# Second mixer: output projection in seven products, its sums placed around the attention, two late reciprocals in halves

**Profile.** One profiled execution on the slowest core, in us unless ns is written; L12 is line 12 of the kernel. 1 busy time (PEld: TensorE's weight loads), 2 busy tenths in 40 slices (PEclk: granted clock), 3 DMA queues, 4 the chain that ended last, 5 costly groups with the idle time before them and its releaser, 6 DMA issues. The chain is left out here.

```text
span 2747.2 us, 30445 instructions
## 1 busy us (share of the span) xinstructions
PE 2647.1 (96%) x11884; PEld 2030.1 (74%) x11884; DVE 1423.5 (52%) x2302; ACT 573.0 (21%) x1074; POOL 934.3 (34%) x766
## 2 busy tenths in 40 slices
PE   8999999999999999999999899999997689999999
PEld 7888888888568888886644556888643544888888
DVE  6444412588746544423498634555562842655521
ACT  2000000332201010002245532222203411222200
POOL 5545331431424444340000223443020833344441
PEclk9999999999999999999999999999998899999999
DMA  7455422221124545421121011223322222222221
GB/s 236 163 169 164 135 84 77 77 76 49 60 64 138 178 161 176 138 85 51 59 64 62 16 47 62 92 92 93 112 50 84 75 81 77 74 81 92 87 86 58
DMA packets 248410, 262.90 MB, mean 96 GB/s; under 512 B 31864, under 2 KB 232908, under 8 KB 248140
## 3 DMA queue, kind: packets, MB, share of 16 engines
q1 hardware_dynamic: 232620, 206.77, 24.0%
q10 hardware_dynamic: 15648, 54.18, 5.8%
HBM read 253.97 MB, written 6.29 MB: 95 GB/s over the span
## 5 line engine op out<-in xcount | busy, mean ns | idle before, releaser
L637 PE MATMUL ps<-hT,ring 128*128 128x256 f32 x2816 | 653.7, 380 | 3.3 <-DVE hT L982 1.2
L637 PEld LDWEIGHTS ps<-hT,ring 128*128 128x128 f32 x2816 | 534.5, 190 | 80.3 <-issue 3.6
L637 PE MATMUL ps<-phase,ring 128*128 128x256 f32 x2112 | 498.6, 379 | 0.5 <-DVE act_t L713 0.4
L565 POOL TENSOR_TENSOR ring<-ring 128x512 f32<-128x512 f32 (+1 forms) x124 | 158.8, 1281 | 924.9 <-DMA ring<-in_ffn_w 442.7
L637 PEld LDWEIGHTS ps<-phase,ring 128*128 128x128 f32 x2112 | 400.4, 190 | 55.2 <-DVE act_t L713 0.8
L693 PE MATMUL ps<-phase,ring 128*128 128x256 f32 x1848 | 400.6, 379 | 1.0 <-issue 1.0
L693 PEld LDWEIGHTS ps<-phase,ring 128*128 128x128 f32 x1848 | 350.6, 190 | 48.8 <-issue 1.4
L719 DVE TENSOR_TENSOR act_t<-u,ps 128x256 f32<-128x256 f32 x176 | 73.4, 421 | 234.3 <-PE ps L637 234.1
L568 POOL TENSOR_TENSOR ring<-ring 128x512 f32<-128x512 f32 (+1 forms) x124 | 191.0, 1540 | 0.0
L570 POOL TENSOR_TENSOR ring<-ring 128x512 f32<-128x512 f32 (+1 forms) x124 | 178.6, 1440 | 0.0
L567 POOL TENSOR_TENSOR ring<-ring 128x512 f32<-128x512 f32 (+1 forms) x124 | 156.7, 1264 | 9.7
(11 more groups left out here) (369 smaller groups left out, 3377.8 us busy)
## 6 DMA issues: line engine op xcount, KB each, us to landing
ring<-in_ffn_w SPq DMA_DIRECT2D x60, 1024.0 KB, 5.4
ring<-in_ffn_w_up SPq DMA_DIRECT2D x44, 1024.0 KB, 5.1
phase<-in_ada_w ACTq DMA_DIRECT2D x64, 512.0 KB, 4.2
ring<-in_w_in SPq DMA_DIRECT2D x19, 1024.0 KB, 5.2
sq<-in_ada_w ACTq DMA_DIRECT2D x32, 512.0 KB, 4.3
ring<-in_attn_w_in SPq DMA_DIRECT2D x14, 1024.0 KB, 5.1
ring<-in_ffn_w_down SPq DMA_DIRECT2D x8, 1408.0 KB, 6.4
ring<-in_ssm_w_glu SPq DMA_DIRECT2D x8, 1024.0 KB, 6.7
```

The lines of the kernel that those rows point to most:

```text
L565: pool.tensor_tensor(s1, a21, a22, ALU.add).then_inc(combined, 1)
L637: mm = pe.matmul(ps[:, 4 * w + bank_of[name], 0:HALF], left[:, c], right[name](c), start=(opens and c == 0), stop=(c == KC // 2 - 1), skip ...
```

**Starting point.**

| what | value |
|---|---|
| median of 3 runs | 2746.49 us (2742.24 to 2750.93) |
| the profiled execution's own time | 2749.03 us |
| its span | 2747.2 us |
| granted clock over the span | 0.979 |
| busy, share of the span: PE, DVE, POOL, ACT | 96%, 52%, 34%, 21% |
| attention's steps, by the small reciprocals of VectorE | 1521.5 to 1610.1 us |
| granted clock 1519 to 1560 us, 1560 to 1615 us | 0.91 to 0.92, 1.00 |
| output projection of the second mixer, first matmul to first norm matmul | 1614.71 to 1671.35 us |
| output projection of the first mixer, the same | 797.22 to 847.19 us |
| a 128x256 token sum of the first mixer on VectorE | 0.42 us |

**Task.**

```python
def dsa_attention(h, positions, w_in, q_gain, k_gain, w_out):
    ...
    q = rope(rms_norm_2(q, q_gain), positions)
    k = rope(rms_norm_2(k, k_gain), positions)
    ...
        s = jnp.einsum('bqhd,bqkhd->bqhk', qb.astype(jnp.float32), kg.astype(jnp.float32)) * HEAD_DIM_2 ** -0.5
        s = jnp.where(valid[:, :, None, :], s, NEG)
        p = jax.nn.softmax(s, axis=-1)
        o = jnp.einsum('bqhk,bqkhd->bqhd', p.astype(v.dtype), vg)
    ...
    return out @ w_out          # (512 x 1024) @ (1024 x 1024)
...
        x = x + g_m * y
        h = rms_norm_2(x, norm_ffn[i]) * (1.0 + sc_f) + sh_f
```

**Modification.** The output projection of the second mixer becomes four groups of seven products (the first mixer's function, called with other operands), each product four matmuls of 256 columns. GpSimd makes its sixteen weight sums (128x512) after its last scaling of the attention. VectorE makes the sixteen token sums (128x256) for it: ten of them one to a step at the head of steps 24 to 33 of the attention, six after its last copy; they need three new buffers, which lie over tables that are no longer read. The two late head norms of steps 3 and 7 become six pieces: half a reciprocal in steps 3 and 5 and the product in step 7, and the same in 9, 11 and 13. ScalarE copies the first product of each group and squares the finished tiles between. The slots of the output weights are given back after seven products each.

```diff
--- before.py
+++ after.py
@@ -181,7 +181,7 @@
 COMBINED0 = running([4 * (FC + (3 * (KC // 2) if k in STRASSEN_DOWN else 0)) for k in range(4)])
 G_MIXED0 = running([4 * NP if k in STRASSEN_DOWN else 0 for k in range(4)])
 M1_SLOTS, M1_TILES = 3 + 6 + 8 + 2 + 3 + 4, 12 + 7 * 6 + 7 * 8 + 4 + 16 + 7 * 4
-M2_SLOTS, M2_TILES = 2 + 1 + 3 + 8 + 1 + 4, 4 + 1 + 1 + 12 + 16 + 4 + 8
+M2_SLOTS, M2_TILES = 2 + 1 + 3 + 8 + 1 + 4, 4 + 1 + 1 + 12 + 16 + 4 + 7 * 4
 SSM_SLOTS, SSM_TILES = 8, 16
 _order = [("ffn0", FFN_SLOTS[0], FFN_TILES[0]), ("mix1", M1_SLOTS, M1_TILES), ("ffn1", FFN_SLOTS[1], FFN_TILES[1]),
           ("mix2", M2_SLOTS, M2_TILES), ("ffn2", FFN_SLOTS[2], FFN_TILES[2]), ("ssm", SSM_SLOTS, SSM_TILES),
@@ -247,7 +247,7 @@
     put(n, e + 4)
     n, e = n + 1, e + 4
     for s in range(4):
-        put(n + s, e + 2 * s + 2)
+        put(n + s, e + 7 * s + 7)
     n, e = SLOT0["ssm"], TILE0["ssm"]
     for b in range(4):
         put(n + 2 * b, e + 4 * b + 3)
@@ -1152,15 +1152,19 @@
 
             return 0 if q % 2 else 4
 
-        def out_mix_dve(dve, at, c, b11, b12, b21, b22, t1, t2, t4):
+        def out_mix_dve(dve, at, c, b11, b12, b21, b22, t1, t2, t4, steps=range(4)):
 
             i = 4 * (KC // 2 * at + c)
-            dve.tensor_tensor(t1, b12, b11, ALU.subtract).then_inc(o_mixed, 1)
-            dve.wait_ge(o_mixed, i + T1_AT)
-            dve.tensor_tensor(t2, b22, t1, ALU.subtract).then_inc(o_mixed, 1)
-            dve.tensor_tensor(b12, b22, b12, ALU.subtract).then_inc(o_mixed, 1)
-            dve.wait_ge(o_mixed, i + T2_AT)
-            dve.tensor_tensor(t4, b21, t2, ALU.subtract).then_inc(o_mixed, 1)
+            if 0 in steps:
+                dve.tensor_tensor(t1, b12, b11, ALU.subtract).then_inc(o_mixed, 1)
+            if 1 in steps:
+                dve.wait_ge(o_mixed, i + T1_AT)
+                dve.tensor_tensor(t2, b22, t1, ALU.subtract).then_inc(o_mixed, 1)
+            if 2 in steps:
+                dve.tensor_tensor(b12, b22, b12, ALU.subtract).then_inc(o_mixed, 1)
+            if 3 in steps:
+                dve.wait_ge(o_mixed, i + T2_AT)
+                dve.tensor_tensor(t4, b21, t2, ALU.subtract).then_inc(o_mixed, 1)
 
         def outputs_pe(pe, at, n0, x0, right, first):
 
@@ -1838,7 +1842,17 @@
         mx2 = r2.take(6)
         nm2 = r2.take(6)
         sum2 = r2.take(6)
+        r_gained = r2.at
         gained = [r2.take(T) for _ in range(4)]
+        out_mix2 = phase[:, r_gained:r_gained + 3 * (KC // 2) * HALF].rearrange("p (s c t) -> p s c t", s=3, c=KC // 2)
+        assert r_gained + 3 * (KC // 2) * HALF <= 24576
+
+        def heads_right(name, c):
+
+            return {"P1": qk2[:, c, 0:HALF], "P2": qk2[:, KC // 2 + c, 0:HALF],
+                    "P3": qk2[:, KC // 2 + c, HALF:], "P4": out_mix2[:, 2, c], "P5": out_mix2[:, 0, c],
+                    "P6": out_mix2[:, 1, c], "P7": qk2[:, c, HALF:]}[name]
+
         e2, n2 = TILE0["mix2"], SLOT0["mix2"]
         E2_W, E2_V, E2_QK, E2_V3, E2_OUT = 5, 6, 18, 34, 38
         C2_V, C2_QK, C2_V3 = 6, 18, 50
@@ -1854,6 +1868,7 @@
         evac2 = sem("proj2_evacuated")
         swapped2 = sem("index_halves_swapped")
         s_gained = sem("gained_tables")
+        s_hlate = sem("late_head_norms")
         roped2 = sem("index_roped")
         s_logit = sem("index_logits")
         s_relu = sem("index_relu")
@@ -2003,8 +2018,10 @@
             for st in range(NU2 + 3):
                 if st < NU2:
                     u, (pair, i) = st, UNITS2[st]
-                    if i == 0:
+                    if i == 0 and pair < 6:
                         pe.wait_ge(s_hn, 2 * (9 + pair))
+                    if i == 0 and pair >= 6:
+                        pe.wait_ge(s_hlate, 3 * (pair - 5))
                     if u >= 2:
                         pe.wait_ge(s_mask2, 3 * (u - 2) + 2)
                     for s in range(2):
@@ -2039,13 +2056,7 @@
                                            v2[:, j, h * HD:(h + 1) * HD], pt2[u % 2][:, s, j * P:(j + 1) * P],
                                            start=(j == 0), stop=(j == i))
                     mm.then_inc(s_pv2, 1)
-            for m in range(KC):
-                if m % 2 == 0:
-                    slot_wait(pe, n2 + 15 + m // 2)
-                if m >= 4:
-                    pe.wait_ge(x_ready, 5 * KC + m - 3)
-                gemm(ps[:, m % 4, :], n2 + 15 + m // 2, m % 2, lambda c: qk2[:, c, :],
-                     first=(lambda c: pe.wait_ge(s_o2, c + 1)) if m == 0 else None)
+            outputs_pe(pe, 1, n2 + 15, 5 * KC, heads_right, lambda c: pe.wait_ge(s_o2, c + 1))
 
         def mix2_act(act):
             for t in range(5):
@@ -2206,9 +2217,28 @@
                     head_norm(t - 1)
             dve.wait_ge(s_bias, 3)
 
+            def late_norm(v, step):
+
+                if step < 2:
+                    half = rbuf[v % 2][:, step * HALF:(step + 1) * HALF]
+                    dve.wait_ge(s_hroot, v + 1)
+                    dve.reciprocal(half, half).then_inc(s_hlate, 1)
+                else:
+                    dve.wait_ge(s_hlate, 3 * (v - 14) + 2)
+                    dve.tensor_tensor(qk2[:, v, :], qk2[:, v, :], rbuf[v % 2][:, :], ALU.mult).then_inc(s_hlate, 1)
+
+            def mix_heads(c, steps):
+
+                d = KC // 2 + c
+                dve.wait_ge(s_o2, d + 1)
+                out_mix_dve(dve, 1, c, qk2[:, c, 0:HALF], qk2[:, c, HALF:], qk2[:, d, 0:HALF], qk2[:, d, HALF:],
+                            out_mix2[:, 0, c], out_mix2[:, 1, c], out_mix2[:, 2, c], steps)
+
             for st in range(NU2 + 2):
-                if st in (3, 7):
-                    head_norm(14 if st == 3 else 15)
+                if st in (3, 5, 7, 9, 11, 13):
+                    late_norm(14 if st < 9 else 15, (st - 3) % 6 // 2)
+                if st >= 24:
+                    mix_heads((st - 24) // 4, ((st - 24) % 4,))
                 if 1 <= st <= NU2:
                     u = st - 1
                     o = 2 * (u % 3)
@@ -2234,7 +2264,9 @@
                     if u >= 2:
                         dve.wait_ge(s_pv2, u - 1)
                     dve.tensor_copy(pt2[u % 2][:, 1, 0:w], ps[:, 5, 0:w]).then_inc(s_tcd, 1)
-            residual_dve(dve, 5, e2 + E2_OUT, lambda m: m % 4, lambda m: shift_of(0, 2, m))
+            mix_heads(2, (2, 3))
+            mix_heads(3, range(4))
+            outputs_dve(dve, 1, 5, e2 + E2_OUT, lambda m: shift_of(0, 2, m))
 
         def mix2_pool(pool):
 
@@ -2243,6 +2275,8 @@
                 for s in range(2):
                     x, o = soft2[u % 3][:, s, 0:(i + 1) * P], 2 * (u % 3) + s
                     pool.tensor_scalar(x, x, sum2[:, o:o + 1], 0.0, ALU.mult, ALU.add).then_inc(s_norm2, 1)
+            for q in range(KC // 2):
+                out_combine_pool(pool, 1, n2 + 15 + q, q)
 
 
         def conv_weight(l, tap, half, p):
@@ -3179,8 +3213,7 @@
                 norms_act(act)
                 shift_act(act, 4, 0, lambda c: shift_of(0, 0, c))
                 mix2_act(act)
-                for m in range(KC):
-                    square(act, 5, m)
+                outputs_act(act, 1, e2 + E2_OUT, lambda m: square(act, 5, m))
                 norm_act(act, 5)
                 shift_act(act, 5, KC, lambda c: shift_of(0, 3, c))
             if on(4):
```

**Predicted.** No engine was full in the attention's steps, a loop through four engines; TensorE bound the output projection. Terms -3.9 - 6.1 - 0.3 + 0.5 = -9.8 us gave 2736.7 us, 8 times in 10 between 2732 and 2742.

**After the run.** Run time stayed within half a per cent, down by 0.3%.

The changed kernel takes 2738.81 us, median of 15 runs (2735.56 to 2739.85), beside 2745.96 us for the kernel before in the same runs (2742.24 to 2750.93): 7.15 us less, ratio 0.997 with a 95% interval of 0.9964 to 0.9977. The forecast was 2736.7 us, 9.8 us less. The gain is 0.26%, just inside the 0.3% beyond which the forecast counted a kernel as faster.

What follows compares the result with a forecast made beforehand.

Steps and rivals of the forecast that it cites:

- The halves: Attention's early steps: two late reciprocals cost 7.4 us whole; in halves 3.4 us stay exposed, products 0.1 us; gain 3.9 us.
- The ten token sums in the late steps: Attention's late steps: ten added VectorE sums of 0.42 us fit in idle time of 0.50 to 1.25 us; 0.5 us allowed.
- The seven products' own rate: Second output projection: 54.6 us falls to the first mixer's 48.5 us; gain 6.1 us, plus 0.3 us for a last residual half.
- the overlap: Projection start: last six token sums run during TensorE's first product, which needs none; GpSimd's first two weight sums finish before the second.
- the strongest way to a slower kernel: Attention loop lengthens by whatever is put in, ten steps by 0.42 us; with late products, 2750 us; slower given chance 0.04.
- Its last clause: Output projection, within the slower case: products start late and stall for 10 us or more, taking back the rest of the gain.

**Why the total came out close and two of its terms wrong.**

The time forecast was 2736.7 us, in a range of 2732 to 2742 us; 2738.81 us was measured, and the direction held. But the forecast gain of 9.8 us became 7.15 us, 0.26% of the kernel before. That is just inside 0.3%, an outcome given a chance of 0.29 against 0.67 for more than 0.3%; the interval, 0.23% to 0.36%, has the bound within it. By the lengths of the two stages the output projection brought 1.2 us where 6.4 us were forecast, and the attention 5.3 us where 3.4 us were (3.9 us less 0.5 us for added sums). The time came out within 2.1 us because these two errors partly cancel, and that part is luck. Point by point:

- **The main cause of the measured gain is the reciprocal in halves.** With the two late reciprocals split and nothing else changed, the kernel before gains 5.2 us (2740.08 us for 2745.27); with both made whole again in the changed kernel it takes 5.7 us more (2744.51 us for 2738.81). The seven products without the halves give 0.8 us, which the interval does not tell from nothing, and on top of them 1.3 us.
- **The halves were forecast at 3.9 us and brought 5.5 us.** VectorE does one small reciprocal (128x2) in each of the 32 units; from the first unit's to the last unit's it is 88.58 us before and 83.12 us after. The term that was mis-sized is how much of a half lengthens the loop. The forecast let each half hide only in VectorE's idle time before the small reciprocal of its own step (1.17 or 0.50 us) and counted the rest, 1.2 us for a half in the poorer kind of step. But part of the delay is made up in idle times of other steps. A plain period of four steps takes 10.51 us, with VectorE busy for 6.57 us. The period with one half and one product took 11.10 us, 0.6 us more, though VectorE had 2.0 us more to do (8.58 us busy); the one with two halves took 11.40 us, 0.9 us more, for 2.9 us more to do (9.45 us). 1.2 and 1.7 us had been counted for the halves in them. A whole reciprocal and its product, 4.0 us in one step, was more than could be made up: the period took 14.25 us, and TensorE stood up to 3.75 us in a row in the kernel before:

```profile
1531.15 0.84 PE L2024 MATMUL ps<-const,phase 128*128 128x128 f32 x6 [3.75 <-DVE phase L2236]
```

  The clock fell behind it. In the kernel before two stretches show this (us, busy time and count of each engine, granted clock, DMA share, GB/s):

```profile
1531.00:1537.00 6.00, 5.85 (x42) 4.11 (x42) 3.15 (x15) 3.20 (x11) 2.09 (x4) 0.72 0.01 3
1545.00:1551.00 6.00, 5.58 (x40) 3.97 (x42) 3.46 (x15) 4.01 (x12) 2.09 (x4) 0.72 0.00 1
```

  After each whole norm, behind idle times of 3.75 and 2.10 us, the clock fell to a mean of 0.72 of full over 6 us. In the changed kernel, where TensorE's longest idle time in these steps is 1.37 us, it stays at full:

```profile
1514.00:1550.00 36.00, 32.15 (x232) 19.24 (x232) 27.56 (x99) 21.89 (x68) 12.84 (x26) 1.00 0.01 1
```

  The forecast had charged the stall and left out part of what the slower matmuls cost behind it: the period of four steps after the 14.25 us one, with no norm in it, took 1557.81 - 1546.52 = 11.29 us, 0.8 us over a plain one.
- **The ten token sums in the late steps** were given 0.5 us and cost next to nothing. From the small reciprocal of the sixteenth unit, behind the norms' steps, to that of the last it is 1610.09 - 1568.31 = 41.78 us before and 1599.54 - 1557.80 = 41.74 us with the sums. The attention's whole stage takes 90.21 us with halves and sums and 90.09 us with the halves alone.
- **The seven products' own rate was right.** With the weight sums left out the stage from the first product to the first norm matmul took 49.87 us for 56.64 us of the plain projection, 6.8 us less; 6.4 us had been forecast from the first mixer's projection of the same form.
- **The step that failed is the overlap: that the last six token sums run while TensorE does its first product, and so cost nothing.** The forecast took a token sum at 0.42 us, which it takes alone. It put GpSimd's first weight sums right behind GpSimd's last scaling, in the same microseconds, and never asked what the two do to each other. Beside the weight sums each of the six took 1.08 to 1.49 us, the last ended 6.9 us after the first product's start instead of 2.3 us, TensorE stood 3.65 us, and its clock then was 0.66 of full over 5 us, about 1.7 us more. With GpSimd's weight sums left out the same six sums took 0.42 us each, no idle time was left, the clock stayed at 1.00 and the kernel took 2732.16 us, 6.65 us less. With the weight sums only moved behind the token sums, and none left out, the token sums took 0.42 us too. So it is the overlap of the two engines that makes them slow and not the sums' place in the series. Of the 6.8 us that the products earn, 5.6 us go back here (55.47 - 49.87), 5.3 us of it in the idle time and the clock. Taking away the overlap alone does not bring them back: with the weight sums moved behind, TensorE stood 3.04 us for GpSimd's second weight sum, and the kernel took 2738.80 us, as long as the changed one.
- The Trainium skill, page "SBUF — State Buffer", section "Who interferes with whom", says that a VectorE instruction with two SBUF inputs contends with a GpSimd instruction that reads SBUF, and one with at most one SBUF input (outside the two-port modes) does not. The trace agrees on both: the token sums, two SBUF inputs, went from 0.42 to 1.49 us, and a sum of one SBUF and one PSUM operand, wholly inside a weight sum (1615.17 to 1615.58 us in 1614.92 to 1616.37 us), took 0.41 us.
- As the strongest way to a slower kernel the forecast had named that the loop lengthens by all that is put into it, for 2750 us. That did not come about in the loop, as the periods above show. Its last clause, products that start late and stall, did, at half of the 10 us named there.

**What to carry to other kernels.**

Price an elementwise sum by a row in which the other engine is doing what it will do then. Here VectorE and GpSimd sums on SBUF operands in the same microseconds ran at GpSimd's pace, one VectorE sum to a GpSimd sum. Moving one behind the other only swapped which of them TensorE waits for (3.04 us for 3.65), so one of the two needs an earlier place; no run here tried one. And in a pipelined loop where every engine has some idle time, cut a long instruction until each piece is near the idle time of a step: two 3.34 us reciprocals as four of 1.74 us on the same engine gave 5.2 us with no work saved.

**What the runs showed of the hardware that was not expected.**

- Contention is uneven. Beside a VectorE sum a GpSimd sum of 128x512 took 1.44 us for 1.27, while VectorE's took 1.48 for 0.42, one finished per weight sum. GpSimd's scaling of one operand by a per-partition number disturbed less: token sums beside it took 0.54 and 0.67 us. A residual update with two SBUF inputs took 1.51 us beside a weight sum and 0.48 us with none; TensorE did not stand for it.
- What a TensorE idle time costs depends on more than its length. The same 3.65 us before the same matmul was followed by 5 us at a granted clock of 0.66 in the changed kernel, and by 5 us at 0.50 and 5 more at 0.88 in the one with the whole reciprocals, by estimate 1.7 and 3.1 us lost. The same 3.75 us behind the first whole reciprocal was followed by 6 us at 0.72 in the kernel before and at 0.50 in that other one. Each kernel was profiled once, so whether the kernel or the execution makes the difference stays open. The Trainium skill, page "TensorE: Matmul & The Clock Gate", Part 1, has the array at half rate after idleness and back at full after sustained work; the trace agrees, with rows at 0.50 and at 1.00.
- A reciprocal on VectorE takes about five times as long as a product of the same shape: 3.34 us for 128x512 where the product takes 0.69 us. A half of it took 1.74 us, barely more than half.
- Code that is the same in all kernels started the attention at 1513.15 to 1521.11 us in the profiles. Differences of single spans below 8 us say nothing here; stage lengths and medians do.
